# Sums of squares over channel tiles kept by GpSimd in four-byte numbers, with one matmul of ones a half at the end

### What does this kernel compute?

```python
def rmsnorm(x, g):
    xf = x.astype(jnp.float32)
    y = xf * lax.rsqrt(jnp.mean(xf * xf, axis=-1, keepdims=True) + EPS)
    return (y * g.astype(jnp.float32)).astype(x.dtype)

def _mixer_layer(...):
    hn = rmsnorm(u, norm_w)
    z_ssd, xbc, dt_raw, z_sc, b_sc, c_sc, h_sc = jnp.split(hn @ w_in, SPLITS, axis=-1)
    ...
    y = y.reshape(b, t, D_SSD) * jax.nn.silu(z_ssd.astype(jnp.float32))
    y_ssd = rmsnorm(y, ssd_norm_w).astype(u.dtype)
    v = c_sc * h_sc
    ...
    y_sc = b_sc * causal_dwconv(v_full, conv_sc_w)
    y_sc = rmsnorm(y_sc * jax.nn.silu(z_sc), sc_norm_w)
    out = jnp.concatenate([y_ssd, y_sc], axis=-1) @ w_out
    return u + out, ...
```

### What was edited?

GpSimd now adds the squares of the tiles, in four-byte numbers, into one 128x512 tile for each half: the first square is copied, the other 15 are added. When all 16 are in, one four-byte matmul of ones a half sums over the partitions. For the z branch the kept tile is the one that later holds the reciprocal root; for the short convolution two new tiles are made, whose memory is shared with four small ones that are through by then. ScalarE's square of a tile waits for GpSimd's addition where it waited for TensorE's matmul. The additions stand in GpSimd's list between the loads of weights. What is left out of the diff declares semaphores and rewrites accesses to the tiles that share memory.

```diff
@@ -194,7 +194,10 @@
         identf, triL, triU, onesf = cm[:, 0:128], cm[:, 128:256], cm[:, 256:384], cm[:, 384:512]
         identb = sb("identb", [128, 128], BF16)
         onesb = sb("onesb", [128, 128], BF16)
-        negacs = sb("negacs", [128, 8, 32], F32)
+        sums_a = sb("sums_a", [128, 512], F32)
+        sums_b = sb("sums_b", [128, 512], F32)
+        ssum = [sums_a, sums_b]
+        negacs = sums_a[:, 0:256].rearrange("p (c h) -> p c h", c=8)
         halo_f = sb("halo_f", [128, 2, 32], F32)
         sel_block = sb("sel_block", [96, 8], BF16)
         sel_head = sb("sel_head", [96, 4], BF16)
...
@@ -1007,25 +1010,37 @@
                 c0, c1 = HALVES[half]
                 e.wait_ge(*dve_z.at(15))
                 if k >= 2:
-                    e.wait_ge(*pe_zn.at(k - 2))
+                    e.wait_ge(*pool_zn.at(k - 2))
                 e.activation(out=sqz[k % 2], in_=post[i][:, c0:c1], func=AF.Square).then_inc(*act_zn("square", k))
             elif k == 36:
                 e.wait_ge(*dve_zn.at("mean", 1))
                 e.activation(out=rstz, in_=rstz, func=AF.Sqrt).then_inc(*act_zn("root"))
 
-        def zn_pe(e, k):
+        def zn_pool(e, k):
+
             if 0 <= k < 32:
                 half, i = k // 16, k % 16
+                kept = rstz[:, 512 * half:512 * (half + 1)]
                 e.wait_ge(*act_zn.at("square", k))
-                if k == 16:
+                if i == 0:
+                    e.tensor_copy(out=kept, in_=sqz[k % 2]).then_inc(*pool_zn(k))
+                else:
+                    e.wait_ge(*pool_zn.at(k - 1))
+                    e.tensor_tensor(out=kept, in0=kept, in1=sqz[k % 2], op=ALU.add).then_inc(*pool_zn(k))
+
+        def zn_pe(e, k):
+            if k in (16, 32):
+                half = k // 16 - 1
+                e.wait_ge(*pool_zn.at(k - 1))
+                if half:
                     e.wait_ge(*dve_zn.at("mean", 0))
-                e.matmul(bank(7), lhsT=onesb[:], rhs=sqz[k % 2], start=(i == 0), stop=(i == 15)).then_inc(*pe_zn(k))
+                e.matmul(bank(7), lhsT=onesf, rhs=rstz[:, 512 * half:512 * (half + 1)], start=True, stop=True).then_inc(*pe_zn(half))
 
         def zn_dve(e, k):
-            if k in (15, 31):
-                half = k // 16
+            if k in (16, 32):
+                half = k // 16 - 1
                 c0, c1 = 512 * half, 512 * (half + 1)
-                e.wait_ge(*pe_zn.at(k))
+                e.wait_ge(*pe_zn.at(half))
                 e.tensor_scalar(out=rstz[:, c0:c1], in0=bank(7), scalar1=1.0 / D, scalar2=EPS, op0=ALU.mult, op1=ALU.add).then_inc(*dve_zn("mean", half))
             elif k == 37:
                 e.wait_ge(*act_zn.at("root"))
...
@@ -1041,15 +1056,24 @@
             for half, (c0, c1) in enumerate(HALVES):
                 e.wait_ge(*dve_gate.at("sc", OF_JOB[JS + 4 * f + 3][2]))
                 if f >= 1:
-                    e.wait_ge(*pe_sum.at(f - 1, half))
+                    e.wait_ge(*pool_sq.at(f - 1, half))
                 e.activation(out=sqb[half], in_=ysc[f][:, c0:c1], func=AF.Square).then_inc(*act_sq(f, half))
 
-        def sc_sum_pe(e, f):
+        def sc_sum_pool(e, f):
+
             for half in range(2):
                 e.wait_ge(*act_sq.at(f, half))
                 if f == 0:
-                    e.wait_ge(*act_ssd.at("fin", 3))
-                e.matmul(bank(5 + half), lhsT=onesb[:], rhs=sqb[half], start=(f == 0), stop=(f == 15)).then_inc(*pe_sum(f, half))
+                    e.tensor_copy(out=ssum[half][:], in_=sqb[half]).then_inc(*pool_sq(f, half))
+                else:
+                    e.wait_ge(*pool_sq.at(f - 1, half))
+                    e.tensor_tensor(out=ssum[half][:], in0=ssum[half][:], in1=sqb[half], op=ALU.add).then_inc(*pool_sq(f, half))
+
+        def sc_sum_pe(e):
+            e.wait_ge(*act_ssd.at("fin", 3))
+            for half in range(2):
+                e.wait_ge(*pool_sq.at(15, half))
+                e.matmul(bank(5 + half), lhsT=onesf, rhs=ssum[half][:], start=True, stop=True).then_inc(*pe_sum(half))
 
         def sc_norm_act(e):
             for half, (c0, c1) in enumerate(HALVES):
...
@@ -1059,7 +1083,7 @@
         def sc_norm_dve(e):
             e.wait_ge(*dve_gate.at("sc", OF_JOB[JS + 63][2]))
             for half, (c0, c1) in enumerate(HALVES):
-                e.wait_ge(*pe_sum.at(15, half))
+                e.wait_ge(*pe_sum.at(half))
                 e.tensor_scalar(out=acc[1][:, c0:c1], in0=bank(5 + half), scalar1=1.0 / D, scalar2=EPS, op0=ALU.mult, op1=ALU.add).then_inc(*dve_norm("mean", half))
             for half, (c0, c1) in enumerate(HALVES):
                 e.wait_ge(*act_norm.at("root", half))
...
@@ -1396,9 +1420,7 @@
                     zn_pe(e, slot - 6)
                     if slot in ROUND_AT:
                         rows_pe(e, ROUND_AT[slot])
-                    if JOBS[j][0] == "H" and b == 0 and j > JS + 1:
-                        sc_sum_pe(e, JOBS[j][1] - 1)
-            sc_sum_pe(e, 15)
+            sc_sum_pe(e)
             snorm_pe(e)
             out_pe(e)
 
...
@@ -1578,9 +1600,16 @@
                     w_pool(e, JZ + 5 + 2 * i)
             for j in range(JS, JS + 64):
                 w_pool(e, j)
+                for b in range(3):
+                    zn_pool(e, 3 * (j - JS) - 12 + b)
+                if (j - JS) % 4 == 0 and j - JS >= 8:
+                    sc_sum_pool(e, (j - JS) // 4 - 2)
                 if j == JS + 40:
                     wout_pool(e, 0)
-            for p in range(1, 8):
+            sc_sum_pool(e, 14)
+            wout_pool(e, 1)
+            sc_sum_pool(e, 15)
+            for p in range(2, 8):
                 wout_pool(e, p)
 
         def sync_program(e):
```

More of the change, by code:

```diff
@@ L152, in build @@
         pe_smp, act_smp, dve_smp = sig("pe_smp"), sig("act_smp"), sig("dve_smp")
-        pe_sum, act_sq = sig("pe_sum"), sig("act_sq")
+        pe_sum, act_sq, pool_sq = sig("pe_sum"), sig("act_sq"), sig("pool_sq")
         act_gate, dve_gate = sig("act_gate"), sig("dve_gate")
         act_z, dve_z = sig("act_z"), sig("dve_z")
-        act_zn, dve_zn, pe_zn = sig("act_zn"), sig("dve_zn"), sig("pe_zn")
+        act_zn, dve_zn, pe_zn, pool_zn = sig("act_zn"), sig("dve_zn"), sig("pe_zn"), sig("pool_zn")
         act_norm, dve_norm, pe_norm = sig("act_norm"), sig("dve_norm"), sig("pe_norm")
@@ L207, in build @@
         wdt = sb("wdt", [128, 16, 32], BF16)
-        dtP = sb("dtP", [128, 8, 32], F32)
-        dtaP = sb("dtaP", [128, 8, 32], F32)
+        dtP = sums_b[:, 0:256].rearrange("p (c h) -> p c h", c=8)
+        dtaP = sums_b[:, 256:512].rearrange("p (c h) -> p c h", c=8)
         dtO, dtaO = dtP, dtaP
@@ L212, in build @@
         dtS = sb("dtS", [16, 2, 32], F32)
-        sm = sb("sm", [128, 8, 32], F32)
+        sm = sums_a[:, 256:512].rearrange("p (c h) -> p c h", c=8)
         ss = sb("ss", [128, 8], F32)
@@ L398, in sums_pe @@
         def sums_pe(e, part):
-            flat = dtaO[:].rearrange("p c h -> p (c h)")
+            flat = dtaO.rearrange("p c h -> p (c h)")
             if part == 0:
@@ L418, in sums_act @@
             if part == 0:
-                e.activation(out=sm[:], in_=sums7, func=AF.Exp).then_inc(*act_sums("end"))
+                e.activation(out=sm, in_=sums7, func=AF.Exp).then_inc(*act_sums("end"))
                 e.activation(out=cd_all, in_=bank(7)[:, 256:512].rearrange("p (c h) -> p c h", c=8), func=AF.Exp).then_inc(*act_sums("total"))
             elif part == 1:
-                e.activation(out=negacs[:], in_=sums7, func=AF.Copy, scale=-1.0).then_inc(*act_sums("negacs"))
+                e.activation(out=negacs, in_=sums7, func=AF.Copy, scale=-1.0).then_inc(*act_sums("negacs"))
                 e.activation(out=e_all, in_=sums7, func=AF.Exp).then_inc(*act_sums("e"))
@@ L431, in sums_dve @@
                 e.wait_ge(*act_sums.at("end"))
-                e.tensor_tensor(out=sm[:], in0=sm[:], in1=dtO[:], op=ALU.mult).then_inc(*dve_sums("w2"))
+                e.tensor_tensor(out=sm, in0=sm, in1=dtO, op=ALU.mult).then_inc(*dve_sums("w2"))
             else:
@@ L435, in sums_dve @@
                 e.tensor_tensor(out=halo_f[0:16, 0, :], in0=halo_f[0:16, 0, :], in1=dtH[:, 0, :], op=ALU.mult).then_inc(*dve_sums("hw2"))
-                e.tensor_scalar(out=acr, in0=negacs[:], scalar1=-1.0, scalar2=None, op0=ALU.mult).then_inc(*dve_sums("acs"))
+                e.tensor_scalar(out=acr, in0=negacs, scalar1=-1.0, scalar2=None, op0=ALU.mult).then_inc(*dve_sums("acs"))
                 for k, name in enumerate(("high", "mid", "low")):
@@ L567, in decay_act @@
             e.wait_ge(*pe_pre.at("decay"))
-            e.activation(out=sm[:].rearrange("p c h -> p (c h)"), in_=bank(5)[:, 0:256], func=AF.Exp).then_inc(*act_pre("decay"))
+            e.activation(out=sm.rearrange("p c h -> p (c h)"), in_=bank(5)[:, 0:256], func=AF.Exp).then_inc(*act_pre("decay"))
         def decay_dve(e):
             e.wait_ge(*act_pre.at("decay"))
```

(2 more changed lines are left out.)

### What does the profiler show before the change?

One profiled execution on the slowest core, in us unless ns is written; L12 is line 12 of the kernel. 1 busy time (PEld: TensorE's weight loads), 2 busy tenths in 40 slices (PEclk: granted clock), 3 DMA queues, 4 the chain that ended last, 5 costly groups with the idle time before them and its releaser, 6 DMA issues.

```text
span 1521.1 us, 25233 instructions; the slowest of 8 cores (1507.5 to 1521.1 us)
## 1 busy us (share of the span) xinstructions
PE 1356.6 (89%) x8918; PEld 807.8 (53%) x8918; DVE 826.8 (54%) x1773; ACT 630.2 (41%) x1270; POOL 103.5 (7%) x146
## 2 busy tenths in 40 slices
PE   1788878899996889988999989998799999999996
PEld 1454444566664555555556656665466653444443
DVE  4545565556555566756446887665466437211117
ACT  4556465447553476576345424443344220000005
POOL 0100000000001121111000000000000000000000
PEclk9879899999998799999999999999799999999998
DMA  9934442333412022122737878889698528332225
GB/s 258 176 73 98 97 106 48 55 64 70 78 38 42 17 42 43 30 41 43 159 63 137 169 167 167 199 174 173 147 201 183 126 64 233 89 77 56 56 56 225
DMA packets 71295, 164.98 MB, mean 108 GB/s; under 512 B 3930, under 2 KB 39130, under 8 KB 65668
## 3 DMA queue, kind: packets, MB, share of 16 engines
q0 software_dynamic: 19152, 81.93, 32.7%
q1 hardware_dynamic: 51648, 81.05, 18.0%
q10 hardware_dynamic: 372, 0.38, 0.1%
HBM read 218.48 MB, written 27.32 MB: 162 GB/s over the span
## 4 chain that ended last, share of the span: by engine, by line
PE 68%; DVE 12%; ACT 7%; issue 6%; DMA 6%; DVEq 0%; ACTq 0%; SPq 0%
PE ps L470 46%; PE ps L1278 13%; DMA ssm_smp<-s_post 2%; DVE s_big L531 2%; DMA s_big<-xs 2%; DMA s_Sf<-xs 2%; DVE s_gi L836 1%; PE ps L344 1%; DVE s_post L1036 1%; DVE s_post L821 1%; DVE s_Sf L856 1%; DVE s_gi L1071 1%; ACT s_gi L774 1%; PE ps L673 1%; ACT s_big L497 1%
## 5 line engine op out<-in xcount | busy, mean ns | idle before, releaser
L470 PE MATMUL ps<-s_big,s_Wp 128*128 128x352 bf16 x4992 | 778.0, 316 | 7.2 <-DVE s_tsb L1138 3.8
L470 PEld LDWEIGHTS ps<-s_big,s_Wp 128*128 128x128 bf16 x4992 | 491.0, 99 | 274.0 <-issue 8.1
L531 DVE SCALAR_TENSOR_TENSOR s_big<-s_big,s_cvec 128x1040 f32<-128x1040 f32 (+1 forms) x132 | 173.2, 1312 | 51.8 <-ACT s_big L505 42.3
L470 PE MATMUL ps<-s_post,s_Wp 128*128 128x512 bf16 x640 | 151.5, 398 | 2.6 <-DVE s_ss L318 2.6
L449 POOL DMA_DIRECT2D s_Wp<-w_cols x124 | 65.9, 533 | 1062.9 <-PE ps L470 1017.9
L976 DVE SCALAR_TENSOR_TENSOR s_post<-s_Sf,s_smp_f,s_post 128x128 f32<-128x128 f32 x256 | 88.8, 347 | 81.8 <-ACT s_post L965 42.7
L1278 PE MATMUL ps<-s_Wp,s_gi 128*128 128x512 bf16 x512 | 114.0, 386 | 3.8 <-DVE s_gi L1071 3.8
L1278 PE MATMUL ps<-s_Wp,s_post 128*128 128x512 bf16 x512 | 112.2, 381 | 0.0
L470 PEld LDWEIGHTS ps<-s_post,s_Wp 128*128 128x128 bf16 x640 | 64.5, 102 | 81.3 <-issue 16.3
L497 ACT COPY s_big<-ps 128x352 f32<-128x352 f32 (+1 forms) x88 | 44.3, 515 | 144.9 <-PE ps L470 144.7
L965 ACT ACTIVATE s_post<-s_post,s_smp_f 128x128 f32<-128x128 f32 x256 | 86.3, 391 | 26.8 <-DMA s_post<-sssm 19.5
(11 more groups left out here) (230 smaller groups left out, 1296.5 us busy)
## 6 DMA issues: line engine op xcount, KB each, us to landing
s_Wp<-w_cols POOLq DMA_DIRECT2D x124, 512.0 KB, 6.5
ssm_smp<-s_post SPq DMA_DIRECT2D x16, 1024.0 KB, 8.0
s_Wp<-w_out POOLq DMA_DIRECT2D x8, 2048.0 KB, 14.9
s_gi<-xs SPq DMA_DIRECT2D x12, 1024.0 KB, 7.5
s_Sf<-scr SPq DMA_DIRECT2D x16, 512.0 KB, 13.7
s_big<-xs SPq DMA_DIRECT2D x6, 1024.0 KB, 24.4
y_own<-s_big SPq DMA_DIRECT2D x6, 1024.0 KB, 4.0
s_Sf<-xs SPq DMA_DIRECT2D x2, 1024.0 KB, 15.9
```

The lines of the kernel that those rows point to most:

```text
L470: ins = e.matmul(bank(bk)[:, 0:c1 - c0], lhsT=Wslot[s][:, kt, :], rhs=src[:, kt, c0:c1], start=(kt == 0), stop=(kt == 15))
L531: e.scalar_tensor_tensor(out=acc[rb][:, lo:hi], in0=raw[rb][:, i + lo:i + hi], scalar=cw(i, ct), in1=acc[rb][:, lo:hi], op0=ALU.mult, op1= ...
```

### What were the times without the change?

| what | before |
|---|---|
| median of the timed runs | 1522.95 us |
| the profiled execution, its own time | 1522.63 us |
| its span, slowest core (cores: 1507.5 to 1521.1) | 1521.1 us |
| TensorE matmuls busy | 1356.6 us (89%) |
| VectorE busy | 826.8 us (54%) |
| ScalarE busy | 630.2 us (41%) |
| GpSimd busy | 103.5 us (7%) |
| chain that ended last: TensorE's share | 68% |
| mean time of GpSimd's addition of 128x2048 four-byte numbers (L864, 8 of them) | 3.6 us |

### What happened to the run time?

Run time went down by 0.63%.

The kernel after the change takes 1513.41 us (median of 5 runs, 1510.52 to 1515.15), the kernel before 1523.35 us (5 runs beside them); the ratio is 0.9937, with a 95% interval of 0.9926 to 0.9948. It is 10 us faster, inside the forecast range, and misses 6 us of the forecast gain.

What follows compares the result with a forecast made beforehand. From about 749 to 1246 us, the gate-branch projections, the chain of waits was taken as nearly all TensorE. Sums gain 8 us, the wait 10, the end loses 2: 1523 - 8 - 10 + 2 = 1507 us, range 1497 to 1518 us.

Steps and rivals of the forecast that it cites:

- both sources of gain: Gate-branch projections and hand-over: sums removed from TensorE's queue, net 8 us; TensorE no longer queued behind ScalarE's square, 10 us.
- Net gain of the sums, 8 us, with 1 us lost to VectorE: Projections: 62 sums at 0.21 us removed, 13 us; two four-byte matmuls added, about 4 us; VectorE nearly full, 1 us lost.
- The long wait, 10 of 16 us: Projections: TensorE's 16.0 us wait for ScalarE's square goes; it runs on several 2.4 us blocks, catch-up leaves 10 us gain.
- The end, 2 us lost: Hand-over to output projection: two GpSimd adds and two four-byte matmuls, about 5 us later; residual tiles' landing hides over half.
- The way to a slower kernel, weight loads late behind GpSimd's waits: GpSimd's queue: weight loads behind adds awaiting ScalarE's squares; two or three about 7 us late give 1530 us; slower 0.07.

### Why was the prediction right, and where its sizes were off?

The kernel was forecast faster, at 1507 us with a range of 1497 to 1518 us; it took 1513.4 us, 10 us less than before. The direction and both sources of gain held: about half of the gain came from the long wait and half from the sums taken off TensorE. The sizes of several terms were off, and much of what the forecast left out cancelled. Below, a block is 16 projection matmuls into one bank; the last 64 jobs have 192 of them, counted from 0, and "early" compares the start of a block with the kernel before, counted from block 0, in the mean over the cores.

**The main cause.** In TensorE's queue, the two sums of squares of a convolution tile stood behind the first H block and waited for ScalarE's square of that tile; ScalarE, in its own order, was waiting for a sample state's transfer. Every projection behind the sums stood still with them, for 12 to 17 us. Taking the sums out of the queue ends that: TensorE runs four blocks further before it has to stop, and blocks 120 to 132 gain 6.1 us. That a change of order does this was shown with the kernel before in which the same sums only stand eight blocks later in TensorE's queue, with no sums on GpSimd at all: these blocks gained 6.5 us, its last block began 11.1 us early against the change's 12.4 us, and it took 1512.0 us against the change's 1513.4 us. So the whole gain is to be had without moving any work. The Trainium skill, TensorE: Matmul & The Clock Gate, section "Step-by-step: what each phase is for", says that matmuls stay in program order and only weight loads are pulled ahead; the trace agrees, as independent projections stood 16.0 us behind one sum.

The other half are the sums themselves and the shorter stops that they caused, 6.3 us net. With only the z branch's sums on GpSimd the long wait was still there (15.3 us on one core), and the kernel took 1515.8 us, 7 us less than before, with the last block 8.8 us early.

**Why the change brought no more than the sums moved.** GpSimd's 60 additions of 128x512 hold up VectorE. VectorE's instructions with two SBUF inputs wait for an addition that is under way (0.29 us became 1.18 us, at the longest 2.4 us), 34 us in all. With the additions cut to one column, every wait kept, the kernel took 1497.4 us, 16 us less than the change.

Step by step:

- **Net gain of the sums, 8 us, with 1 us lost to VectorE: this step failed in its parts.** The prediction took VectorE to be nearly full around 860 to 906 us and gave 1 us for that, without asking what GpSimd's additions do to VectorE. In fact the additions cost 12 us of projection time (the last block is 24.4 us early with short additions and 12.4 us with full ones). Between blocks 30 and 60 alone, 7.7 us of the lead are lost, where the kernel with short additions loses none of it.
- Two errors in the same term went the other way and hid much of it, which was luck. A four-byte matmul in the midst of projections held TensorE for 0.86 us; 2.05 us was charged, read from one that ran at a granted clock of 0.50 of full speed. And the kernel before lost a further 3.5 us where the z sums went from the first half of the columns to the second (a 2.1 us wait for VectorE to empty the bank, and 3.81 us in place of 2.39 us for the block behind it, at a granted clock of 0.50). That went away with the sums, and the forecast had left it out. In place of -8 us the term, outside the long wait, measured 6.3 us (12.4 less 6.1).
- **The long wait, 10 of 16 us: mechanism right, size off.** TensorE ran on, as forecast, until VectorE owed it a bank, for four blocks, which is the 10 us. But it resumed no earlier than before, at 1072.8 us in the mean over cores in both kernels, so the 4.1 us that were early by block 120 are contained in the lead of 10.2 us at block 132, and the forecast had counted them on top. VectorE's state came 4 us earlier, but VectorE updates the state before it empties the bank, and TensorE went on 3.5 us behind the state. The new wait is 6 to 12 us by core where the old one was 12 to 17 us.
- **The end, 2 us lost: right for the mean, too small for the slowest core.** From the last projection to the end the mean over cores grew by 2.4 us, that of the slowest core by 4.5 us. The output matmuls begin 8.8 us after the last projection in place of 5.6 us, as GpSimd's last additions and the four-byte matmuls were expected to do, where 5 us had been put for it. An addition took 1.15 us; the 0.9 us was a quarter of an instruction of 2048 columns that is called an addition in the table but multiplies, by an operand spread over the columns. What the prediction did not ask for is a race of two transfers: five cores issue 2 MB of output weights up to 1.4 us ahead of the last 1 MB of residual rows, and on the slowest of them the rows then take 17 us. The kernel before had this race too, on six cores, with 14 to 16 us for the rows, but there these cores were less far behind the others (272.3 to 275.6 us for this part against 270.5 us of the other two cores; now 276.5 to 280.1 us against 272). With the weights held until the rows had landed, every core needed 272 to 274 us for this part; that kernel took 1508.1 us, about 5 us less, though measured at another time.
- **The way to a slower kernel, weight loads late behind GpSimd's waits:** did not happen. TensorE waited for no weight load. GpSimd was the engine to look at, but for what it does to VectorE.

In numbers: -6.3 (sums, all losses in) - 6.1 (long wait) + 2.4 (end) = -10.0 us for the mean over cores, which agrees with the spans: the mean span fell from 1515.3 to 1505.1 us. The forecast had -8 - 10 + 2 = -16 us.

The two branches of the change were also tried apart. The convolution's sums alone on GpSimd gave 1513.1 us, the z branch's alone 1515.8 us, against 1513.4 us for both: the first gives all of the gain by itself and the second most of it, and together they load VectorE's full stretch with both sets of additions.

What stays open: how much of the time that the additions cost is their hold on VectorE alone. The kernel with short additions also shortens the chain from ScalarE over GpSimd; by the trace between 780 and 905 us that chain held VectorE for 2.3 us at most, of 8.8 us. Why the cores with the weights first are further behind after the change than before was not tried either.

### What carries over to other kernels?

A matmul that waits for another engine stops every independent matmul behind it in TensorE's queue. Before taking it out, try to move it later: here that alone gave the whole gain, with the same work on every engine. A gain ahead of a wait for a transfer may be swallowed by the wait: look whether the engine resumes any earlier. Work moved to GpSimd is not free when VectorE runs instructions with two SBUF inputs at the same time: add the length of the GpSimd instructions that will overlap them to VectorE's load, and see whether VectorE is full anywhere. And where two engines issue large transfers within a microsecond of each other, make the order certain, so that the one that is needed first goes first. A price read from a row holds for the clock of that row: look at the granted clock beside it.

### What did the runs show of the hardware?

- GpSimd and VectorE hold one another up where VectorE reads two SBUF tiles: a 0.29 us VectorE instruction took up to 2.4 us, a 1.15 us GpSimd addition up to 2.1 us, and a VectorE instruction with an input in PSUM kept its 0.52 us.
- GpSimd's addition of 128x512 took 1.15 us, where a quarter of its 128x2048 multiplication (3.6 us) gives 0.9 us.
- A four-byte matmul of 128x512 took 1.02 us at full granted clock and 2.05 us at 0.50.
- A wait of TensorE also costs clock. Kernel after, 1280 to 1300 us, on core 2 with the 3.9 us wait and on core 6 without (busy us by engine, PEclk, transfer share, GB/s):

```profile
1280.00:1300.00 20.00, 16.00 (x61) 6.47 (x61) 4.35 (x7) 0.00 (x0) 0.00 (x0) 0.83 0.47 116
...
1280.00:1300.00 20.00, 20.00 (x94) 8.64 (x92) 3.75 (x6) 0.00 (x0) 0.00 (x0) 1.00 0.15 27
...
1293.00:1296.00 3.00, 3.00 (x8) 1.03 (x7) 1.33 (x3) 0.00 (x0) 0.00 (x0) 0.50 0.02 5
```

The mean granted clock of these 20 us was 0.83 of full speed on the core with the wait and 1.00 without it; behind the wait, from 1293 to 1296 us (last line, core 2), it was 0.50. By the wait and the clock together, 61 matmuls were recorded in place of 94.
- A 1 MB load issued 1.1 us behind a 2 MB one landed after 17 us, and issued 0.8 us ahead of it after 5 us.
